# First attention turns reordered, ScalarE copies two more value tiles, and two sets of loads issued in the stage before

**Profile.** The page is one execution under the profiler, slowest core; times in us unless marked ns, Lnnn a source line. Parts: engine busy times, 40 slices in busy tenths (PEclk is TensorE's granted clock), DMA queues, the critical chain, the costliest instruction groups (busy, mean ns, idle before and its releaser), DMA issues.

```text
span 732.7 us, 10403 instructions; the slowest of 8 cores (720.2 to 732.7 us)
## 1 busy us (share of the span) xinstructions
PE 694.5 (95%) x4275; PEld 543.9 (74%) x4275; DVE 415.1 (57%) x618; ACT 293.1 (40%) x379; POOL 152.9 (21%) x188
## 2 busy tenths in 40 slices
PE   8999999999899999999999997989999899999996
PEld 6786668888777788787888664646666688788884
DVE  4714305446897533233232456896764597987874
ACT  5612124135121201212112464447644846766662
POOL 2212222246322222223231014460500000000000
PEclk9998998999999999999999998589999989988889
DMA  7926200101123222111118686222262799799950
GB/s 237 285 76 228 92 30 0 62 30 56 65 68 82 63 73 58 59 58 59 58 48 265 217 249 210 58 79 67 85 216 101 238 333 298 216 346 341 339 185 29
DMA packets 31281, 103.65 MB, mean 141 GB/s; under 512 B 12497, under 2 KB 13185, under 8 KB 25090
## 3 DMA queue, kind: packets, MB, share of 16 engines
q1 hardware_dynamic: 31024, 102.89, 44.2%
q10 hardware_dynamic: 210, 0.09, 0.1%
HBM read 94.98 MB, written 8.00 MB: 141 GB/s over the span
## 4 chain that ended last, share of the span: by engine, by line
PE 79%; DVE 15%; ACT 5%; issue 1%; ACTq 0%; DVEq 0%
PE PS L1858 17%; PE PS L735 17%; PE PS L258 14%; PE PS L847 5%; PE PS L1223 4%; PE PS L490 3%; PE PS L1567 2%; PE PS L852 2%; PE PS L1590 1%; PE PS L1574 1%; PE PS L878 1%; PE PS L207 1%; PE PS L478 1%; PE PS L400 1%; DVE cum L1778 1%
## 5 line engine op out<-in xcount | busy, mean ns | idle before, releaser
L1844 DVE TENSOR_TENSOR late_lo<-ring,late_hi 128x2048 fp32r<-128x2048 f32 x41 | 93.6, 2291 | 19.0 <-ACT late_hi L1840 18.8
L236 POOL CAST w_hi<-w_raw 128x256 fp32r<-128x256 f32 (+1 forms) x74 | 36.0, 526 | 270.9 <-PE PS L735 149.1
L735 PE MATMUL PS<-hT_lo,w_hi 128*128 128x512 f32 (+1 forms) x224 | 89.5, 400 | 0.0
L735 PE MATMUL PS<-hT_hi,w_hi 128*128 128x512 f32 (+1 forms) x224 | 89.4, 399 | 0.0
L735 PE MATMUL PS<-hT_hi,w_lo 128*128 128x512 f32 (+1 forms) x224 | 89.3, 399 | 0.0
L1840 ACT ACTIVATE late_hi<-ring 128x2048 fp32r<-128x2048 f32 x41 | 78.0, 1912 | 23.9 <-PE PS L1858 21.3
L241 POOL TENSOR_TENSOR w_lo<-w_raw,w_hi 128x256 fp32r<-128x256 f32 (+1 forms) x74 | 77.7, 1079 | 1.9
L258 PE MATMUL PS<-hT_hi,w_hi 128*128 128x512 f32 x144 | 59.2, 411 | 1.9 <-DVE hT_lo L315 1.9
L258 PE MATMUL PS<-hT_hi,w_lo 128*128 128x512 f32 x144 | 57.9, 402 | 0.0
L258 PE MATMUL PS<-hT_lo,w_hi 128*128 128x512 f32 x144 | 57.7, 400 | 0.0
L735 PEld LDWEIGHTS PS<-hT_hi,w_lo 128*128 128x128 f32 x224 | 42.8, 191 | 7.8
(11 more groups left out here) (347 smaller groups left out, 1384.8 us busy)
## 6 DMA issues: line engine op xcount, KB each, us to landing
ring<-in_w_own SPq DMA_DIRECT2D x42, 1024.0 KB, 10.2
gate_raw<-in_w_own SPq DMA_DIRECT2D x24, 512.0 KB, 5.0
w_raw<-in_w_ctx SPq DMA_DIRECT2D x23, 512.0 KB, 4.0
own_raw<-in_w_own SPq DMA_DIRECT2D x4, 2048.0 KB, 10.5
staged<-staging SPq DMA_DIRECT2D x12, 512.0 KB, 4.2
xin<-in_x SPq DMA_DIRECT2D x8, 512.0 KB, 6.6
svraw<-staged SPq DMA_DIRECT2D x1, 2048.0 KB, 10.4
skT<-staged SPq DMA_DIRECT2D x2, 1024.0 KB, 7.2
```

Of the source, the lines that this page charges most:

```text
L236: cast = nc.gpsimd.tensor_copy(w_hi[b][:, ks], w_raw[b][:, ks])
L735: last = nc.tensor.matmul(PS[:, 6 + half, s.start - 512 * half:512], w[b][:, k, :], r[:, k, s], start=(n == 0), stop=(n == PER_JOB - 1))
L1844: nc.vector.tensor_tensor(late_lo[i % NSPLIT][:], ring[i % NRAW][:], late_hi[i % NSPLIT][:].bitcast(F32), ALU.subtract).then_inc(late_low, 1)
```

**Timings so far.**

- time, median of 3 runs: 737.37 us (735.55 to 787.16)
- time of the profiled execution: 734.54 us
- its span, slowest core: 732.7 us (cores 720.2 to 732.7)
- TensorE matmul busy: 694.5 us (95%)
- VectorE busy: 415.1 us (57%)
- ScalarE busy: 293.1 us (40%)
- GpSimd busy: 152.9 us (21%)
- chain that ended last: TensorE 79%, VectorE 15%, ScalarE 5%
- mean granted TensorE clock, dies: 0.959 and 0.941 of full speed

**Reference program.**

```python
h = rms_norm(x, g_mix_pre)
(gq, gk, gv, gz, ga, gb, nq, nkv, ngate, sq, sk, sv, merge_logits) = split(h @ w_in)
y_a = gated_deltanet(gq, gk, gv, gz, ga, gb, ...)              # 4 heads of 128, chunks of 64
y_b = native_sparse_attention(nq, nkv, ngate, ...)             # 8 heads of 64, 2 groups of keys
y_c = stick_breaking_attention(sq, sk, sv)                     # 8 heads of 64
gate = sigmoid(merge_logits).reshape(b, s, 3, 1024)
merged = gate[0] * (y_a @ w_br_gdn) + gate[1] * (y_b @ w_br_nsa) + gate[2] * (y_c @ w_br_sb)
x = x + rms_norm(merged @ w_out, g_mix_post)
x = x + rms_norm(square(relu(rms_norm(x, g_ff_pre) @ w_ff1)) @ w_ff2, g_ff_post)

# native sparse attention, compressed branch: its probabilities feed an output and the choice of blocks
kc, vc = windows(k_cmp) @ cmp_wk, windows(v_cmp) @ cmp_wv
p_cmp = softmax(where(cmp_valid, qh @ kc, -1e30)) * cmp_valid
o_cmp = p_cmp @ vc
imp = p_cmp @ overlap                                          # which 8 blocks of 64 are selected
# stick-breaking: a running sum over the keys for each head
cum = cumsum(where(causal, log_sigmoid(-z), 0))
a = where(causal, exp(log_sigmoid(z) + cum[-1] - cum), 0)
```

**Modification.**

- VectorE, turn 4: the compressed-branch work (sum, reciprocal, two products, the sum over heads) stands ahead of the softplus, running sum and addition of the stick-breaking head.
- TensorE, turn 5: value tile 4 is turned before the compressed probabilities, not after them. Tile 5 stays behind them.
- Value tiles 4 and 5 are copied out by ScalarE instead of VectorE.
- ScalarE, turns 0 and 1: the copies of value tiles 0 to 3 are put between the copy, absolute value, exponential and logarithm of the stick-breaking head instead of behind them.
- The constants of the sparse attention (592 KB) are loaded in the middle of the delta stage instead of at the start of attention. For this the delta rule's constants are laid out anew, an unused section is dropped, and the attention constants start behind those still in use.
- The first three gate quarters are issued after the store of projected piece 10 and an earlier step of the last pair (`y5B` instead of `y6B`), ahead of the store of piece 11 and of the load of `svraw`.

```diff
-G_SECTIONS = (("tri", P), ("dneg", P), ("ones", P), ("eye", HALF)) + (("d16", HALF), ("l4", HALF), ("l5", HALF))
+G_SECTIONS = (("dneg", P), ("d16", HALF), ("l4", HALF), ("l5", HALF), ("tri", P), ("ones", P))
+G_KEPT = P + 3 * HALF
...
             blocks_out(1)
+            sp.wait_ge(ss_ok, GH)
+            sp.wait_ge(gs_p, 1)
+            sp.dma_start(consts[:, G_KEPT:o], A["c_nsa"]).then_inc(n_in, 16)
             for piece in range(2 * AHEAD_IN, NST + AHEAD_IN):
                 if piece < NST:
                     piece_in(piece)
                 piece_out(piece - AHEAD_IN)
+                if piece - AHEAD_IN == NST - 4:
+
+                    GP.wait(sp, 3, "y5B")
+                    for i in range(GRAW):
+                        load_gate(sp, i)
                 if piece - AHEAD_IN == NST - 3:
 
                     GP.wait(sp, PAIRS - 1, "tokB")
@@ -820,9 +830,6 @@
                         sp.wait_ge(stored[i], 16 * (S_KC // 2))
                     sp.dma_start(svraw[:], staged[S_SV:S_SV + 4].rearrange("m p t -> p m t")).then_inc(sb_in, 16)
 
-                    GP.wait(sp, PAIRS - 1, "y6B")
-                    for i in range(GRAW):
-                        load_gate(sp, i)
                     sp.wait_ge(w_split, P_STAGED + NST)
...
-        NI, o = {}, 0
+        NI, o = {}, G_KEPT
...
             load_gate(sp, GRAW)
-            sp.dma_start(consts[:, 0:o], A["c_nsa"]).then_inc(n_in, 16)
             sp.dma_start(wcmp[1][:], A["cmp_wv"]).then_inc(wc_in[1], 16)
...
         def act_values(act, i):
             act.wait_ge(v_tr, i + 1)
-            nc.scalar.activation(sv_tok[:, i].rearrange("p t n -> p (t n)"), pair(2), ACT.Copy).then_inc(v_tok, 1)
-
-        def dve_values(dve, i):
-            dst = (vwin, vslc)[i - 4][:]
-            dve.wait_ge(v_tr, i + 1)
-            if i == 4:
-                dve.wait_ge(kc_done, 2)
             first = TB - WT if i == 4 else 0
-            nc.vector.tensor_copy(dst[:, first:TB].rearrange("p t n -> p (t n)"), pair(2)[:, first * P:T]).then_inc(v_tok, 1)
+            dst = sv_tok[:, i] if i < 4 else (vwin, vslc)[i - 4][:, first:TB]
+            nc.scalar.activation(dst.rearrange("p t n -> p (t n)"), pair(2)[:, first * P:T], ACT.Copy).then_inc(v_tok, 1)
...
+                pe_values(pe, 4)
                 pe_cmp_turn(pe)
-                pe_values(pe, 4)
                 pe_values(pe, 5)
...
         def act_cmp(act, h):
-            if h in (0, 1):
-                for i in range(2):
-                    act_values(act, 2 * h + i)
...
                 nc.scalar.activation(vc[:], PS[:, 7, P:2 * P], ACT.Copy).then_inc(vc_ok, 1)
+                act_values(act, 4)
                 CP.wait(act, 0, "turned")
                 CA.done(nc.scalar.activation(pcT[:].rearrange("p h n -> p (h n)"), PS[:, 6, :], ACT.Copy))
+                act_values(act, 5)
...
             if h == 5:
-                dve_values(dve, 4)
-                dve_values(dve, 5)
-
                 dstep(red(imp, P4[:, :, 0:64].rearrange("p g (j f) -> p g j f", f=4), AX_X, ALU.add))
...
+                if h == 0:
+                    act_values(act, 0)
                 if not odd and during(s, SU):
                     SB.wait(act, s, "copy")
                     if s >= 2:
                         SB.wait(act, s - 2, "prefix")
                     SB.done("abs", nc.scalar.activation(l, z, ACT.Abs))
+                    if h == 0:
+                        act_values(act, 1)
                     SB.wait(act, s, "abs")
                     SB.done("exp", nc.scalar.activation(l, l, ACT.Exp, scale=-1.0))
                 act_cmp(act, h)
                 act_keys(act, h)
+                if h == 1:
+                    act_values(act, 2)
                 if odd and during(s, SU):
                     SB.wait(act, s, "exp")
                     SB.done("log", nc.scalar.activation(l, l, ACT.Ln, bias=1.0))
+                if h == 1:
+                    act_values(act, 3)
                 act_gate(act, h)
...
+                if h == 4:
+                    dve_cmp(dve, h)
                 if not odd and during(s - 1, SU):
...
-                dve_cmp(dve, h)
+                if h != 4:
+                    dve_cmp(dve, h)
```

More of the change, by code:

```diff
@@ L70, in gdn_constants @@
     f = lambda m: m.astype(np.float32)
-    gdn = [f(row <= col), np.where(row <= col, 0.0, NEG).astype(np.float32), np.ones((P, P), np.float32)]
+    sums = [f(row <= col), np.ones((P, P), np.float32)]
+    gdn = [np.where(row <= col, 0.0, NEG).astype(np.float32)]
     row, col = row % HALF, col[:, 0:HALF]
-    gdn += [f(row == col), f(row // 16 == col // 16)]
+    gdn += [f(row // 16 == col // 16)]
     for level in (4, 5):
@@ L76, in gdn_constants @@
         gdn.append(f((row // b % 2 == 0) & (col // b == row // b + 1)))
-    return np.ascontiguousarray(np.concatenate(gdn, 1))
+    return np.ascontiguousarray(np.concatenate(gdn + sums, 1))
 def nsa_constants(core):
```

**Forecast.** TensorE, busy 95% of the span, was taken as the bound, so only its idle time in the first attention turns could return: 4.2 + 2.5 + 1.3 = 8.0 us from 737.4, about 729.4; predicted 729 us, range 723.5 to 735.5.

**After the run.** Change in run time: -1.6%.

The changed kernel takes 723.4 us (median of 4 runs, 721.9 to 725.6) against 736.5 us for the kernel before on the same chip. Executions in which one die was held at a lower clock than the other are left out of this and the later ratios. The ratio is 0.9838, with a 95% interval of 0.9812 to 0.9864: a gain of 0.0162 x 736.5 = 11.9 us, and of 10.0 to 13.8 us by the ends of the interval. The profiled execution took 721.9 us, with a span of 720.1 us.

The account below looks back on a forecast made before the run.

Parts of the forecast that it names:

- The wait for the probabilities: Attention turn 5: TensorE's 4.2 us wait for the compressed probabilities goes, as VectorE makes them in its 4.65 us idle time.
- The chain of value tiles behind it: Before the first mask: tile 4 turned earlier and two copies on ScalarE shorten turning, copying, turning again by about 2.5 us.
- The earliest turns: First attention turns: value copy wait removed, constants out of the queue bring later gate quarters forward; 1.3 us in all.
- the 2.0 us wait for a value copy: Earliest attention turns, TensorE: it goes, but mostly becomes a wait for the next gate quarter, landing only near 427.8 us.
- The loads cost nothing in the delta stage: Delta stage: the loads moved there take nothing, since their results are wanted tens of microseconds later.
- The rival way to a slower time: Earlier gate quarters delay piece 11's store and the stick-breaking values; attention begins some 8 us later: 738 us, no own chance.

**Why the prediction was right in its direction and short in its size.**

**The main cause of the measured outcome** is the new order on VectorE. Before the change TensorE stood idle 4.2 us for the compressed probabilities, and the clock granted to it was 0.54 in the 7.2 us behind. With only the old order put back into the changed kernel, the stretch from the first attention product to the first mask took 44.85 us instead of 40.05; with the new order alone put into the kernel before, it took 45.95 us instead of 49.75. So it carries 3.8 to 4.8 of the 9.7 us that the stretch gained.

- **What bounds the kernel, and where.** The prediction held that only TensorE's idle time in the first attention turns could be given back, and that everything behind it merely moves forward. It was right about the place: from the first mask to the last the kernel took 95.3 us before and 95.2 after. It was not right that only idle time can be given back: 1.85 us of the gain was time in which TensorE was busy, at the lower level of its clock.
- **The wait for the probabilities, predicted 4.2 us.** Its mechanism was right: VectorE was idle 4.65 us for a logarithm and did the compressed work only behind the next head. The part of the trace with this wait, from the last product of the second compression to the turning of the probabilities, shrank by 3.35 us, not 4.2, since the turning of value tile 4 and TensorE's other work now stand in it.
- **The chain of value tiles behind it, predicted 2.5 us.** This is the term that was mis-sized: it gave 4.15 us (from the turning of the compressed probabilities to the first mask, 7.05 us before and 2.90 after). The prediction counted ScalarE's copies and the earlier turning, but took TensorE's durations in that stretch as fixed. They had been read at a granted clock of 0.54 (turning tile 5 took 1.94 us, and takes 1.06 at 1.00). With TensorE kept busy through the wait by spare products, and the order of the work as before, this part shrank from 7.05 to 5.20 us: 1.85 us belong to the clock. The copies and the earlier turning are worth 2.9 us on top of the new order, since without them the part takes 5.80 us instead of 2.90; that is close to the 2.5 us predicted for them. The new order by itself gave the other 1.25 us (7.05 to 5.80): the 1.85 us of the clock, less some 0.6 us because VectorE, with its old copies, came to them later.
- **The earliest turns, predicted 1.3 us.** They gave 2.1 us (from the first product to the last of the second compression, the one of the values), and the reasoning was wrong on one point. It said that the 2.0 us wait for a value copy would mostly become a wait for the next gate quarter, so that ScalarE's order was worth little there. Putting back ScalarE's order cost 2.55 us, and putting back the loads 1.7 us; either took the end of the second compression back by 1.7 to 1.8 us. Each alone leaves a wait where the other removed one, so the 2.1 us need both: with only one of the two in place, up to the second compression 0.3 or 0.4 us was gained. The clock has a share here as well, which the prediction did not have: with ScalarE's order put back, two cores waited the same 2.48 us for the first copy, and the one whose clock then fell took 43.0 us for the whole stretch, the one whose clock held 41.4 us. The single undoings add up to 4.8 + 1.7 + 2.7 + 2.55 = 11.75 us, more than the 9.7 us of the whole, in part for the same reason.
- **The loads cost nothing in the delta stage.** The rival way to a slower time was that the earlier gate quarters hold back the store of a piece and the load of the stick-breaking values, so that attention begins later. The load of those values did go out later, 24.5 us ahead of the first product (379.6 against 404.1 us) instead of 30.6 us (slowest core of each kernel), but it landed 13.2 us after its issue, with some 11 us to spare. The time gained in the attention stage was not lost ahead of it: the first product came at 404.0 to 405.6 us (medians of the eight cores) in the four traces with the earlier loads, and at 404.7 to 405.2 us in three with the old ones. The one trace with the old loads that stands apart, 409.8 us in the profiled execution of the kernel before, had a granted clock of 0.95 to 0.96 on cores 4 to 7 in its first 200 us, where the others had 0.97 to 1.00.
- **The sum.** Predicted were 8.0 us, shown are 9.7 us in the stretch. The measured gain, 11.9 us, has an interval from 10.0 to 13.8 us, so it is somewhat more than what the stretch shows; on the 737.4 us from which the prediction started, the ratio gives 725.4 us. The other 2 us are not attributed, and on the other chips the times moved by less than the stretch: with one part put back each, the kernels were 4.9, 8.0 and 7.0 us faster than the kernel before in the stretch, and 1.2, 3.7 and 6.5 us in their times. The clock moves single executions by more than this. In the two profiled ones attention began 5.8 us earlier in the changed kernel (medians), which the loads do not explain, as said above. The products of the MLP (start of the first to start of the last) took from 90.8 to 106.2 us on cores of one and the same execution of the changed kernel, with the granted clock; their median was 101.1 us before and 99.3 after, and 93.1 us on another chip in the kernel before with TensorE kept busy. No run shows that the change has a part in that.

**What to carry to other kernels.**

A wait of TensorE can be worth more than its length: read the granted clock of the stretch behind it, and cost the products there by their durations at the upper level. On an engine that works in program order, look for idle time in front of a long chain of its own, and ask whether the short work that another engine waits for was ready by then. Where two parts of a change each remove a wait that the other would leave, neither is worth much alone, and the single undoings add up to more than the whole.

**What the runs showed of the hardware.**

The clock fell behind several waits of TensorE: 0.54 in the 7.2 us behind a wait of 4.2 us, 0.65 in the 3.4 us behind one of 3.7 us, and a group of gate products took 3.78 instead of 1.88 us behind one of 2.95 us. The length of the wait did not decide it alone: in one execution two cores waited 2.48 us at the same place, and the turning behind it took 1.07 us on one and 1.94 us on the other. With the wait of 4.2 us filled by spare products the clock stayed at 1.00. That this costs almost half as much as the wait itself (1.85 us beside 4.2) had not been expected.

The MLP of the changed kernel showed another level. In one execution, from 610 to 690 us, with TensorE busy all the time, cores 0, 1, 6 and 7 were granted 0.81 and the others 0.97 to 1.00. Cores 6 and 2 (columns: span, then busy us and instructions of TensorE's products, its loads, VectorE, ScalarE, GpSimd; granted clock, DMA share, GB/s):

```profile
610.00:690.00 80.00, 80.00 (x318) 66.62 (x318) 63.15 (x38) 52.30 (x37) 0.00 (x0) 0.81 0.97 321
```

```profile
610.00:690.00 80.00, 80.00 (x369) 66.20 (x368) 68.50 (x42) 56.57 (x43) 0.00 (x0) 1.00 0.86 296
```

In the same 80 us core 2 ran 369 products where core 6 ran 318, and its MLP products took 90.8 us against 106.2. The Trainium skill, "TensorE: Matmul & The Clock Gate", section "Seeing it yourself", tells of a peak-current limiter that takes a whole die to 13/16 (81.2%) of the clock once a third core of it runs dense matmuls. The level agrees with the 0.81 here. That it takes the whole die does not: cores 0 and 1 had it, and cores 2 and 3 of the same die had not, with all of them equally busy; the measurement decides.
